# Moving four more modulation groups from TensorE to VectorE, and opening three weight buffers earlier

**Profiler page.** The page is one execution under the profiler, slowest core; times in us unless marked ns, Lnnn a source line. Parts: engine busy times, 40 slices in busy tenths (PEclk is TensorE's granted clock), DMA queues, the critical chain, the costliest instruction groups (busy, mean ns, idle before and its releaser), DMA issues.

```text
span 813.5 us, 11682 instructions; the slowest of 8 cores (805.8 to 813.5 us)
## 1 busy us (share of the span) xinstructions
PE 773.3 (95%) x4968; PEld 583.5 (72%) x4968; DVE 442.5 (54%) x614; ACT 242.4 (30%) x332; POOL 73.1 (9%) x135
## 2 busy tenths in 40 slices
PE   2999999999999999999999899999999999989975
PEld 1576465665778888787899688888887787666643
DVE  2448595958786789866679454637245230220001
ACT  2425122132662542324235131313231013121101
POOL 4004042240001000110010011101000000000000
PEclk9999999999999999999999999999999999999999
DMA  8978886835127334684582998797755899999994
GB/s 268 318 252 249 273 223 222 246 105 196 52 95 243 128 121 139 211 261 150 168 272 83 317 313 290 263 309 248 253 199 196 297 315 327 326 339 340 339 334 149
DMA packets 36387, 191.82 MB, mean 236 GB/s; under 512 B 4720, under 2 KB 4976, under 8 KB 21104
## 3 DMA queue, kind: packets, MB, share of 16 engines
q1 hardware_dynamic: 24768, 151.82, 56.1%
q0 software_dynamic: 11136, 37.95, 15.5%
q10 hardware_dynamic: 432, 1.31, 0.4%
HBM read 182.21 MB, written 0.26 MB: 224 GB/s over the span
## 4 chain that ended last, share of the span: by engine, by line
PE 80%; DMA 7%; DVE 6%; ACT 4%; issue 2%; POOL 1%; SPq 0%; DVEq 0%; ACTq 0%
PE ps L1050 15%; PE ps L692 13%; PE ps L649 9%; PE ps L651 8%; PE ps L650 8%; PE ps L701 7%; DMA w_raw<-w_stream 4%; PE at_ps L931 3%; DMA spread<-ypad 2%; PE at_ps L789 2%; PE at_ps L1210 2%; ACT w_hi L1307 1%; PE at_ps L756 1%; PE at_ps L1142 1%; PE at_ps L1017 1%
## 5 line engine op out<-in xcount | busy, mean ns | idle before, releaser
L649 PE MATMUL ps<-h_hi,w_hi 128*128 128x512 f32 (+1 forms) x304 | 114.1, 375 | 2.7 <-DVE h_lo L1839 1.6
L651 PE MATMUL ps<-h_hi,w_lo 128*128 128x512 f32 (+1 forms) x304 | 110.1, 362 | 0.0
L650 PE MATMUL ps<-h_lo,w_hi 128*128 128x512 f32 (+1 forms) x304 | 109.9, 362 | 0.0
L692 PE MATMUL ps<-h_hi,w_hi 128*128 128x512 f32 x240 | 95.9, 399 | 0.0
L692 PE MATMUL ps<-h_lo,w_hi 128*128 128x512 f32 x240 | 93.7, 390 | 0.0
L1050 PE MATMUL ps<-w_raw,h_own 128*64 128x256 f32 x736 | 84.1, 382 | 1.1 <-DVE h_own L2112 0.8
L1918 DVE SCALAR_TENSOR_TENSOR y_sb<-ypad,cols,y_sb 128x512 f32<-128x512 f32 x112 | 75.3, 749 | 0.4 <-ACT y_sb L1453 0.4
L1707 DVE TENSOR_TENSOR w_lo<-w_raw,w_hi 128x2048 fp32r<-128x2048 f32 x28 | 64.1, 2290 | 19.8 <-ACT w_hi L1307 19.8
L1050 PEld LDWEIGHTS ps<-w_raw,h_own 128*64 128x64 f32 x736 | 51.9, 137 | 27.9 <-issue 3.1
L649 PEld LDWEIGHTS ps<-h_hi,w_hi 128*128 128x128 f32 x304 | 57.4, 189 | 16.1 <-issue 5.4
L1783 DVE SCALAR_TENSOR_TENSOR mod_acc<-mod_chunk,c_silu,mod_acc 128x1024 f32<-128x1024 f32 x42 | 53.9, 1282 | 26.0 <-DMA mod_chunk<-mod_stream 24.5
(11 more groups left out here) (272 smaller groups left out, 1214.0 us busy)
## 6 DMA issues: line engine op xcount, KB each, us to landing
w_raw<-w_stream SPq DMA_DIRECT2D x119, 1024.0 KB, 11.1
mod_chunk<-mod_stream POOLq DMA_DIRECT2D x56, 512.0 KB, 7.2
spread<-ypad POOLq DMA_DIRECT2D x64, 131.0 KB, 6.9
mod_chunk<-mod_stream SPq DMA_DIRECT2D x15, 512.0 KB, 8.3
early_chunk<-mod_stream SPq DMA_DIRECT2D x9, 512.0 KB, 8.9
y_sb<-mod_stream SPq DMA_DIRECT2D x8, 512.0 KB, 9.9
gs_sb<-mod_stream SPq DMA_DIRECT2D x8, 512.0 KB, 13.8
w_raw<-w_stream SPq DMA_DIRECT2D x6, 512.0 KB, 15.2
```

The lines of the kernel that those rows point to most:

```text
L649: nc.tensor.matmul(out_ap, a_hi, b_hi, start=start, stop=False, skip_group_check=True)
L650: nc.tensor.matmul(out_ap, a_hi, b_lo, start=False, stop=False, skip_group_check=True)
L651: last = nc.tensor.matmul(out_ap, a_lo, b_hi, start=False, stop=stop, skip_group_check=True)
L692: nc.tensor.matmul(ps[:, bank, m, :], w_hi[:, slot, k, c], part[:, k, :], start=k == 0 and part is src_hi, stop=False, skip_group_check=True)
```

**Timings so far.**

| what | value |
|---|---|
| median of three runs | 816.34 us |
| the profiled execution's own time | 815.26 us |
| its span, slowest core | 813.5 us |
| busy: PE, PEld, DVE, ACT, POOL | 773.3, 583.5, 442.5, 242.4, 73.1 us |
| DVE multiply-add on a late chunk, L1783 | mean of one 1282 ns |
| DMA packets | 191.82 MB, mean 236 GB/s |
| copy of the last product's second half / issue of the output's store | 805.01 / 810.99 us |

**Computes.**

```python
# first block, layers 0 (convolution) and 1 (pooling)
sh, sc, gt = split(silu(c) @ w_mod[i] + b_mod[i], 3)
h = rms(x, norm_g[i]) * (1 + sc) + sh
x = x + gt * mixer_i(h)          # conv: 1024->3*1024, 31 taps per channel, 1024->1024; pool: window means, grouped product
# second block
shift1, scale1, gate1, shift2, scale2, gate2 = split(silu(c_2) @ w_ada + b_ada, 6)
proj = modulate(rmsnorm(x, g_norm1), shift1, scale1) @ w_in
merged = g_sb * (stick_breaking_attention(proj) @ w_proj_sb) + g_ret * (retention(proj) @ w_proj_ret)
x = x + gate1 * (merged @ w_out)
a, u = split(modulate(rmsnorm(x, g_norm2), shift2, scale2) @ w_ffn_in, 2)
x = x + gate2 * ((silu(a) * u) @ w_ffn_out)
out = rmsnorm(x, g_final)
```

**Patch.** Groups 6 to 9 of the modulation are summed by VectorE like the later ones: TensorE's early chunks end at group 6 (24 instead of 40), two more pairs go through `late` and `late_sum`, and the sums and turns get new places. GpSimd issues the late chunks between its spread transfers. Three raw buffers (15, 16 and a new 17) open after the last group of attention, for which the arrays of the retention are laid out anew. The last product's parts come in another order, and its norm's sum over the first half of the channels is a step of its own. Shortened:

```diff
-    items = [("pick_h",), ("sk", 0), ("own_h",), ("sv", 0), ("late_sum", 3), ("sq", 0), ("late_turn", 8), ("split", 2), ("sq", 1), ("br", 0), ("scores", 0), ("late", 2)]
+    items = [("pick_h",), ("sk", 0), ("own_h",), ("sv", 0), ("late", 3), ("sq", 0), ("split", 2), ("late", 1), ("sq", 1), ("late", 2), ("br", 0), ("late_sum", 5), ("scores", 0),
+             ("late_turn", 9), ("late", 2)]
...
-    items += [("ffo", u, i) for i in range(3) for u in range(2)] + [("drain",), ("final",)]
+    items += [("ffo", u, i) for u, i in ((0, 0), (1, 0), (0, 1), (0, 2), (1, 1), (1, 2))] + [("final_first",), ("drain",), ("final",)]
...
-RAW_SLOTS = 17
+RAW_SLOTS = 18
...
-SLOT_OPENS = {after_tile(("rk", 2)) + 8: (8, 10), after_tile(("rk", 3)) + 10: (7, 9), after_tile(("psb", 1)) + 12: (15, 11, 12, 13, 14),
-              after_tile(("psb", 1)) + 17: (16,)}
+SLOT_OPENS = {after_tile(("rg", 2)) + 8: (17,), after_tile(("rq", 0)) + 9: (15, 16), after_tile(("rk", 2)) + 11: (8, 10),
+              after_tile(("rk", 3)) + 13: (7, 9), after_tile(("psb", 1)) + 15: (11, 12, 13, 14)}
...
-EARLY_RING = 5
+EARLY_RING = 4
-MOD_SETS = ((0, 1), (1, 1), (2, 1), (3, 1), (4, 2), (6, 4), (10, 2), (12, 4), (16, 2), (18, 2), (20, 2), (22, 2))
+MOD_SETS = ((0, 1), (1, 1), (2, 1), (3, 1), (4, 2), (6, 4), (10, 2), (12, 2), (14, 2), (16, 2), (18, 2), (20, 2), (22, 2))
-LATE_GROUP = 10
+LATE_GROUP = 6
+LATE_IN = ((7, 10, 13), (7, 10, 13), (8, 11), (8, 11))
...
-        slot_opens |= {15: (s_decayed, RET_HEADS), 16: (mix_done, KB // 2)}
+        slot_opens |= {15: (o_done, GROUPS), 16: (o_done, GROUPS), 17: (z_done, GROUPS)}
...
             for k in range(KB):
+                if k == 5:
+                    pool.wait_ge(sq_used, KB)
                 dw = c_stage[:, C_QDW + 4 * QUADS * k:C_QDW + 4 * QUADS * (k + 1)].rearrange("p (i g) -> p i g", g=4)
...
+            late_loaded = [0]
+            def load_late(n):
+                for l in range(late_loaded[0], late_loaded[0] + n):
+                    c, slot = N_EARLY + l, (N_EARLY + l - N_FIRST) % CHUNK_RING
+                    if l >= CHUNK_RING:
+                        pool.wait_ge(late_step, l - CHUNK_RING + 1)
+                    pool.dma_start(mod_chunk[:, slot], mod_stream[c // MOD_CHUNKS, c % MOD_CHUNKS]).then_inc(late_in[slot], 16)
+                late_loaded[0] += n
+            pool.wait_ge(mods_ready, FIRST_GROUPS)
+            load_late(CHUNK_RING)
             for j in range(4):
                 spread_y(j)
-            for c in range(N_EARLY, N_CHUNKS):
...
+                load_late(len(LATE_IN[j]) if j < 3 else N_LATE - late_loaded[0])
...
-            LATE_AT = {(N_POOL + 2, 1): (mod_turn, 6), (N_POOL + 5, 1): (late_sum, 1), (N_POOL + 7, 3): (late_sum, 2)}
+            LATE_AT = {(N_CONV + 8, 0): (late_sum, 0), (N_CONV_OUT + 2, 3): (late_sum, 1),
+                       (N_POOL + 4, 0): (late_sum, 2), (N_POOL + 5, 0): (mod_turn, 6), (N_POOL + 6, 2): (late_sum, 3), (N_POOL_OUT + 2, 2): (late_sum, 4)}
...
-            def own_norm(i):
+            def own_norm(i, ks=range(KB)):
...
+                if ks[-1] < KB - 1:
+                    return
                 last.then_inc(xo_stat, 1)
...
-                        act.wait_ge(mod_read, N_EARLY)
+                        act.wait_ge(pe_taps_done, KB)
...
+                        act.wait_ge(*((rk_done, 2 * RET_HEADS) if q < 2 else (s_done, RET_HEADS)))
                         nc.scalar.activation(hk[q][:, 0:2, :].rearrange("p j d -> p (j d)"), hk_banks[q][0],
...
                     if t in LOW_AT:
                         n = N_CONV + 2 * j + LOW_AT[t]
                         split(n, n % 2)
+                    late(LATE_IN[j].count(t))
...
             split(N_CONV + 11, 1)
+            late(2)
             root_there(1)
...
-            update_steps(N_CONV_OUT, 2, "conv", 0, (3, 3, 2))
+            update_steps(N_CONV_OUT, 2, "conv", 0, (2, 2, 2))
...
-                late((3, 3, 2, 0)[j])
+                late((3, 3, 3, 1)[j])
...
-            update_steps(N_POOL_OUT, 3, "pool", 8, (3, 3, 0))
+            update_steps(N_POOL_OUT, 3, "pool", 8, (3, 1, 0))
```

More of the change, by code:

```diff
@@ L77 @@
 STEPS = ("own_h", "late", "late_sum", "late_turn", "pick_h", "split", "scores", "after", "attend", "gain2", "rope", "gates", "ret_scores", "turn_h", "mix_h", "drain", "head_squares",
-         "head_norm", "norm2", "final")
+         "head_norm", "norm2", "final_first", "final")
 def plan():
-    items = [("pick_h",), ("sk", 0), ("own_h",), ("sv", 0), ("late_sum", 3), ("sq", 0), ("late_turn", 8), ("split", 2), ("sq", 1), ("br", 0), ("scores", 0), ("late", 2)]
+    items = [("pick_h",), ("sk", 0), ("own_h",), ("sv", 0), ("late", 3), ("sq", 0), ("split", 2), ("late", 1), ("sq", 1), ("late", 2), ("br", 0), ("late_sum", 5), ("scores", 0),
+             ("late_turn", 9), ("late", 2)]
     fill = [("br", 1), ("br", 2), ("br", 3), ("rg", 0), ("rg", 1), ("rg", 2)]
@@ L86, in plan @@
         items += [("split", 2 * g + 3), ("late", 2), ("sk", g + 1), ("late", 2), ("after", g), fill[2 * g], ("attend", g)]
-        items += [("split", 2 * g + 4), ("late", 2), ("sv", g + 1), fill[2 * g + 1], ("late_sum", 4 + g), ("scores", g + 1), ("late_turn", 9 + g)]
+        items += [("split", 2 * g + 4), ("late", 2), ("sv", g + 1), fill[2 * g + 1], ("late_sum", 6 + g), ("scores", g + 1), ("late_turn", 10 + g)]
         items += [("late", 2)] if g < 2 else []
@@ L211 @@
 CHUNK_RING = 3
-EARLY_RING = 5
-MOD_SETS = ((0, 1), (1, 1), (2, 1), (3, 1), (4, 2), (6, 4), (10, 2), (12, 4), (16, 2), (18, 2), (20, 2), (22, 2))
+EARLY_RING = 4
+MOD_SETS = ((0, 1), (1, 1), (2, 1), (3, 1), (4, 2), (6, 4), (10, 2), (12, 2), (14, 2), (16, 2), (18, 2), (20, 2), (22, 2))
 MAX_SET = 4
-M_CONV_GATE, M_POOL_NORM, M_POOL_GATE, M_MIX_NORM = (i + 1 for i in range(4, 8))
-LATE_GROUP = 10
+M_CONV_GATE, M_POOL_NORM, M_POOL_GATE, M_MIX_NORM = (i + 1 for i in (4, 5, 6, 8))
+LATE_GROUP = 6
 N_EARLY = MOD_CHUNKS * LATE_GROUP
 N_LATE = N_CHUNKS - N_EARLY
+LATE_IN = ((7, 10, 13), (7, 10, 13), (8, 11), (8, 11))
 def reads_of(g):
@@ L306, in build_program @@
         mod_chunk = place("mod_chunk", v, CHUNK_RING * 2 * MOD_G, F32)[:, :].rearrange("p (s k c) -> p s k c", s=CHUNK_RING, k=2)
-        early_chunk = [mod_chunk[:, i] for i in range(CHUNK_RING)]
-        early_chunk += [place(f"early_chunk_{i}", var + (92 + 4 * i) * K, 2 * MOD_G, F32)[:, :].rearrange("p (k c) -> p k c", k=2)
-                        for i in range(EARLY_RING - CHUNK_RING)]
         csil = blocks(place("csil", v + 12 * K, KB * PAD_W, F32), PAD_W)
@@ L321, in build_program @@
         first_chunk = [t[:, :].rearrange("p (s k c) -> p s k c", s=4, k=2) for t in (y_flat, gs_flat)]
+        early_chunk = [first_chunk[1][:, i] for i in range(EARLY_RING)]
         sa = blocks(place("sa", v1 + 32 * K, 2048, F32), T)
@@ L330, in build_program @@
         assert quad_at[-1] + 512 * QUADS <= v
-        quad_at += [v + 16 * K, v + 18 * K, v1 + 48 * K + 4 * (N_OWN_CONST + TB * OWN + 8)]
+        quad_at += [v1 + 40 * K, v1 + 42 * K, v1 + 48 * K + 4 * (N_OWN_CONST + TB * OWN + 8)]
         quad = [place(f"quad_{k}", o, 128 * QUADS, F32)[:, :].rearrange("p (i g c) -> p i g c", i=QUADS, g=4) for k, o in enumerate(quad_at)]
@@ L342, in build_program @@
         gp2 = place("gp2", top + 4 * (N_OWN_CONST + TB * OWN), 8, F32)
-        mg = blocks(place("mg", top + 4 * (N_OWN_CONST + TB * OWN + 8), KB * OWN, F32), OWN)
+        x_own = blocks(place("x_own", top + 4 * (N_OWN_CONST + TB * OWN + 8), KB * OWN, F32), OWN)
         rope_own = own_const[:, O_ROPE:O_ROPE + 2 * OWN].rearrange("p (s t) -> p s t", s=2)
         h_own = blocks(place("h_own", var, KB * OWN, F32), OWN)
-        t_own = blocks(place("t_own", var + 2 * K, KB * OWN, F32), OWN)
+        t_own = blocks(place("t_own", 96 * K, KB * OWN, F32), OWN)
         sbq = blocks(place("sbq", var + 4 * K, KB * P, F32), P)
-        x_own = blocks(place("x_own", var + 8 * K, KB * OWN, F32), OWN)
         y_copy = place("y_copy", var + 10 * K, 2 * TILE_W, F32)[:, :].rearrange("p (s c) -> p s c", s=2)
@@ L375, in build_program @@
         rt = blocks(place("rt", v + 8 * K, 2048, F32), T)
-        rk = [blocks(place(f"rk_{i}", v1 + 4 * K * i, 2 * T, F32), T) for i in range(2)]
-        hk_at = (v1 + 8 * K, v1 + 12 * K, v1 + 16 * K, v + 16 * K)
+        rk = [blocks(place(f"rk_{i}", v + 16 * K + 4 * K * i, 2 * T, F32), T) for i in range(2)]
+        hk_at = (v + 8 * K, v + 12 * K, v + 16 * K, v1)
         hk = [place(f"hk_{i}", o, TB * TILE_W, F32)[:, :].rearrange("p (j d) -> p j d", j=TB) for i, o in enumerate(hk_at)]
-        mix = place("mix", v + 8 * K, KB * RET_HEADS * OWN, F32)[:, :].rearrange("p (k h t) -> p k h t", k=KB, h=RET_HEADS)
+        mix = place("mix", v, KB * RET_HEADS * OWN, F32)[:, :].rearrange("p (k h t) -> p k h t", k=KB, h=RET_HEADS)
         o_raw = blocks(place("o_raw", v1, 2 * KB * OWN, F32), OWN)
[L383 to L386, removed]
+        ret = blocks(place("ret", v + 16 * K, 2 * KB * OWN, F32), OWN)
```

(57 more changed lines are left out.)

**Effect.** The kernel now needs 0.55% more time.

| what | before | after |
|---|---|---|
| median of eight runs | 813.88 us | 818.87 us |
| ratio after / before, 95% interval | | 1.0055 (1.0037 to 1.0073) |
| span of the profiled execution | 813.5 us | 817.4 us |
| granted TensorE clock, mean of that core | 0.996 | 0.982 |
| busy: PE, DVE, POOL | 773.3, 442.5, 73.1 us | 768.7, 461.4, 81.4 us |

The kernel became about half a per cent slower, 4.5 us by the ratio, where 14 us less had been forecast.

What follows compares the result with a forecast made beforehand. The prediction took TensorE to bound the front and transfers the end. Net 8 us from front and first attention products, 5 from earlier weight buffers and 1 from the last product's halves made 14 off 816.3: 802 us, range 792 to 813.

Steps and rivals of the forecast that it cites:

- The six multiply-adds: First attention products: six VectorE multiply-adds put in front of the late sum were to cost 2 us more.
- The front: Up to the second block's norm: TensorE 11 us shorter by 16 fewer chunks and two more late sums, 1 us back for stalls.
- The strongest rival: Convolution: VectorE becomes the bound, its chunks landing late; about 822 us, over 833 if later norms wait (over 2% slower: 0.05).
- The three buffers opened earlier: Weight buffers 15, 16, 17 open around 600 to 640 us; 5 us recovered of TensorE's 8.3 us weight waits.
- The halves of the last product apart: Kernel's end: second half no longer queues behind the first, saving about 1 us of 6 us between copy and store.
- the end: Last stretch, taken as bound by transfers: 5 us from earlier weight buffers and 1 us from the last product's halves.

**Why the prediction was wrong.**

The forecast was 802 us, in a range of 792 to 813; the kernel takes 818.87 us against 813.88 before, a ratio of 1.0055 (1.0037 to 1.0073).

**The main cause of the outcome** is a wait in the first attention products. The change puts six multiply-adds of the sixth modulation pair in front of a TensorE sum there. Three of them need chunks that can be asked for only at 451 to 454 us, in the middle of twelve 1 MB weight transfers (issued from 436 to 461 us); they land in 11 to 18 us, VectorE waits for them in order, and TensorE stands idle for 13.7 us where it idled 2.0 before. With those three transfers alone left out the kernel took 0.9953 of the time before, about 8 us less than the changed kernel and faster than before. With part of the weights held back until the pair was done the same three transfers took 6.6 to 6.9 us, which shows that it was the weights beside them.

**The six multiply-adds: the step that failed.** The forecast gave them "2 us more", for VectorE's work of 1.28 us each. The stage grew by 13.6 us on the slowest core and by 14.7 in the median of the eight. The work itself was sized about right: with the three transfers left out, cutting all six multiply-adds to two columns as well made the stretch from the last norm to the mixing products 2.5 us shorter (median of the eight cores), and the ratio 0.9927 (0.9905 to 0.9949) in place of 0.9953 (0.9936 to 0.9970). What was missed is that a multiply-add is also a transfer of 512 KB out of a ring of three, and the waits for three of them cost another 8.2 us. The profile before had the warning: VectorE waited 24.5 us in all for such chunks, and the DMA share was 0.96 to 1.04 in the windows from 450 to 465 us, just where the three would be asked for. About 4 us of the growth stay without a cause: with both the transfers and the work gone, the stretch still takes 4.0 us more than before.

**The front, that is all up to the norm ahead of the second block: half of the forecast.** The forecast took 11 us off TensorE for 16 chunks less and two sums more, gave 1 us back for stalls, and foresaw VectorE close to the bound but not on it. For the convolution this holds: from the first taps to its output product it is 10.3 us less (11.7 in the median of the cores), and VectorE still waits 9.3 us for the taps, where about 3 were expected of 27.2. But up to the last norm the front is only 5.1 us shorter (433.35 to 428.23), where net 10 had been forecast. The stages before and behind the convolution grew, by 1.6 and 3.6 us. Of the 3.6, one late sum that waits 1.5 us for VectorE's multiply-add is a part, on all eight cores; the forecast had no wait at the sums of the pooling layer. The rest of it was not taken apart.

**The rival named the right mechanism in the wrong place.** The strongest rival had VectorE's chunks land late behind the spread transfers of the convolution, with 20 us of new waits and a time of about 822 us. That time is near the measured 818.87 by luck, since in the convolution no multiply-add waited for a chunk; behind the weight burst at 451 us they did.

**The three buffers opened earlier: right in kind, somewhat too large.** The forecast was 5 us, out of the 8.3 us that TensorE waits for weights. With the buffers opening as late as before the kernel took 1.0091, that is 2.9 us more than the changed kernel, and its last stage took 4.4 us more in the median of the cores. TensorE's weight waits fell from 8.3 to 2.6 us on the slowest core, but one of those left, 2.2 us long, is followed by matmuls that run in part at the lower clock (window of 800 to 805 us: 0.66).

**The halves of the last product apart: wrong.** The forecast was that the second half no longer queues behind the first, 1 us; with the end put back as before the kernel took 1.0056 against 1.0055. The norm's sum over the first half now stands in front of the second half's turn, and the sum over the second half takes 1.91 us in place of 1.10, in a window where the granted clock is 0.62.

**The sum of the parts.** On the slowest cores the front gave 5.1 us where 10 were forecast, attention cost 13.6 where 2 were forecast, and the end gave 4.6 where 6 were forecast: +3.9 us in place of -14, and +3.9 is the difference of the two spans. So even with the late transfers left out the kernel was only 3.8 us faster than before and not 14. What then still lacks is the front's missing half, about 4 us in the attention products, and 1 or 2 us at the end.

**What to carry to other kernels.**

Work moved to an idle engine brings its operands' transfers along: ask when each buffer of the ring comes free, what else the DMA engines carry at that moment, and which in-order work stands behind the wait. A place where TensorE depends on another engine's chain should not follow a moment at which many buffers open at once. Holding the bulk transfers back cured only half of it here: it cut the landing from 14 to 7 us and brought back 3.8 of 8 us, and the next chunks, which then ran beside the weights that had been held, landed in 11 us in place of 5.7. And take a stage's change from all cores where the profile has them: on the slowest core alone the multiply-adds' own work looked free, and over eight cores it cost 2.5 us.

**What the runs showed of the hardware.**

- Small transfers took far longer beside a full queue. 512 KB chunks landed in a median of 14.1 us (up to 18.3) beside the 1 MB weights, in 6.8 us with part of the weights held back; from the first issue at 451 us to the last landing at 472 us three of them, 1.5 MB, took 21 us, while the DMA engines moved 331 to 336 GB/s in all from 455 to 475 us. The 1 MB weight loads issued from 451 to 461 us landed in a median of 18.2 us. From 451 to 472 us GpSimd's queue, with a chunk under way throughout, moved 1.81 MB in 489 packets and SyncE's queue 5.06 MB in 690; on the other seven cores GpSimd's queue moved 2.0 to 2.4 MB in the same window.
- TensorE's granted clock fell to 0.50 in the window of 465 to 475 us, in which it was busy for 0.47 us, and was still 0.72 on average in the next 10 us, in which it was busy throughout. Near the end a weight wait of 2.2 us was followed by a window of 5 us at 0.66, and the 32 matmuls behind the wait took 5.41 us, where 32 of the same shape took 3.67 us at full clock (from 456.52 us).
